# Low halves of 34 weight items moved from GpSimd to VectorE in a two-block transformer kernel

## The edit

The set `alone` holds the numbers of the items whose low half GpSimd makes: 8 + 26 = 34 items, from three items past the first query item to three items past those of the 52 banks. It becomes empty. VectorE then makes these subtractions at the places where its program calls `split_next` (before that a call for an item in `alone` only counted), and GpSimd's calls only count. Loads, rounding and matmuls are as they were.

```diff
-        alone = range(first_table_item - PHEADS + LEAD, first_table_item + CAND_BANKS * TILES // 2 + LEAD)
+        alone = ()
```

## What the kernel has to compute

```python
def peer(xn, w_query, sub_keys, u_tab, v_tab):      # per chunk of 128 tokens
    q = (xc @ w_query).reshape(c, PEER_HEADS, 2, D_HALF)          # 8 heads
    sc = jnp.einsum('chpd,hpkd->chpk', q, sub_keys)               # 128 keys per half
    sv, si = lax.top_k(sc, 16)
    cand = (sv[:, :, 0, :, None] + sv[:, :, 1, None, :]).reshape(c, 8, 256)
    cidx = (si[:, :, 0, :, None] * 128 + si[:, :, 1, None, :]).reshape(c, 8, 256)
    fv, fi = lax.top_k(cand, 16)
    idx = jnp.take_along_axis(cidx, fi, axis=-1)
    g = jax.nn.softmax(fv, axis=-1)
    a = gelu(jnp.einsum('chkd,cd->chk', u_tab[idx], xc))
    return jnp.einsum('chk,chkd->cd', g * a, v_tab[idx])
```

## The kernel as it stood

| what | value |
|---|---|
| time, median of 3 (lowest to highest) | 2427.05 us (2422.41 to 2429.91) |
| the profiled execution: time, span | 2426.96 us, 2425.2 us |
| TensorE busy / VectorE / ScalarE / GpSimd, share of the span | 93% / 64% / 41% / 26% |
| GpSimd's subtractions (L2096) | 34, 162.1 us, mean 4.77 us, from 427.6 to 776.5 us |
| VectorE's subtractions (L1421) | 177, 406.1 us, mean 2.30 us |
| rounding to the high half on ScalarE (L911) | 211, mean 1.91 us |
| load of one item of the expert table, issue to landing | median 6.4 us |

### One profiled run, no edit

One profiled execution on the slowest core, in us unless ns is written; L12 is line 12 of the kernel. 1 busy time (PEld: TensorE's weight loads), 2 busy tenths in 40 slices (PEclk: granted clock), 3 DMA queues, 4 the chain that ended last, 5 costly groups with the idle time before them and its releaser, 6 DMA issues.

```text
span 2425.2 us, 27181 instructions
## 1 busy us (share of the span) xinstructions
PE 2243.8 (93%) x11009; PEld 1923.7 (79%) x11009; DVE 1540.6 (64%) x2270; ACT 985.7 (41%) x1433; POOL 630.7 (26%) x343
## 2 busy tenths in 40 slices
PE   6999998999678899898999999999989767999998
PEld 5756887889678899897988888888868556888887
DVE  3574344899988798884566678888742754332233
ACT  3453333333233798893323333323343444222222
POOL 1000002336665344442233344554020012000000
PEclk9999999999889999999999999999989768999999
DMA  3102233226566799898778889999522102232322
GB/s 146 53 18 73 90 122 111 85 85 214 176 200 192 251 358 346 329 355 288 255 255 299 286 311 377 383 383 384 176 94 87 52 9 78 87 104 87 105 89 85
DMA packets 128413, 453.35 MB, mean 187 GB/s; under 512 B 9504, under 2 KB 58784, under 8 KB 99616
## 3 DMA queue, kind: packets, MB, share of 16 engines
q1 hardware_dynamic: 31536, 225.46, 26.3%
q0 software_dynamic: 36864, 134.23, 15.6%
q10 hardware_dynamic: 59888, 91.92, 10.5%
HBM read 406.22 MB, written 45.35 MB: 186 GB/s over the span
## 4 chain that ended last, share of the span: by engine, by line
PE 68%; DVE 17%; ACT 8%; DMA 4%; issue 2%; POOL 1%; ACTq 0%; DVEq 0%
PE bank L419 21%; PE bank L420 21%; PE bank L421 21%; ACT hot_w L1148 2%; ACT staged L1163 2%; DVE low L1421 2%; ACT high L911 1%; DMA row_squared<-in_u_experts,row_i 1%; DVE hot L1762 1%; PE bank L571 1%; DVE top_i L1633 1%; DVE key_score L1635 1%; DVE top_i L1639 1%; PE bank L439 1%; DVE top_v L1637 1%
## 5 line engine op out<-in xcount | busy, mean ns | idle before, releaser
L1421 DVE TENSOR_TENSOR low<-raw,high 128x2048 fp32r<-128x2048 f32 x177 | 406.1, 2297 | 524.6 <-ACT high L911 523.1
L419 PE MATMUL bank<-xt_high,high 128*128 128x384 f32 (+1 forms) x1736 | 639.5, 368 | 26.2 <-ACT hidden L1103 12.7
L420 PE MATMUL bank<-xt_low,high 128*128 128x384 f32 (+1 forms) x1736 | 625.3, 360 | 0.0
L421 PE MATMUL bank<-xt_high,low 128*128 128x384 f32 (+1 forms) x1736 | 625.1, 360 | 0.0
L911 ACT ACTIVATE high<-raw 128x2048 fp32r<-128x2048 f32 x211 | 401.3, 1911 | 250.3 <-DMA raw<-in_weights 143.2
L419 PEld LDWEIGHTS bank<-xt_high,high 128*128 128x128 f32 x1736 | 330.6, 190 | 67.6 <-issue 38.4
L421 PEld LDWEIGHTS bank<-xt_high,low 128*128 128x128 f32 x1736 | 329.8, 190 | 28.4
L420 PEld LDWEIGHTS bank<-xt_low,high 128*128 128x128 f32 x1736 | 330.7, 190 | 26.9 <-issue 0.2
L419 PE MATMUL bank<-high,weight_high 128*128 128x512 f32 x768 | 300.0, 391 | 0.0
L420 PE MATMUL bank<-low,weight_high 128*128 128x512 f32 x768 | 299.0, 389 | 0.0
L421 PE MATMUL bank<-high,weight_low 128*128 128x512 f32 x768 | 299.0, 389 | 0.0
(11 more groups left out here) (253 smaller groups left out, 3249.0 us busy)
## 6 DMA issues: line engine op xcount, KB each, us to landing
raw<-in_weights SPq DMA_DIRECT2D x83, 1024.0 KB, 4.8
raw<-in_u_tiles SPq DMA_DIRECT2D x64, 1024.0 KB, 6.4
raw<-in_v_experts SPq DMA_DIRECT2D x64, 1024.0 KB, 7.2
expert_gates<-staged ACTq DMA_DIRECT2D x12, 2048.0 KB, 11.5
gate_in<-expert_gates ACTq DMA_DIRECT2D x32, 768.0 KB, 10.7
spilled_hidden<-hidden ACTq DMA_DIRECT2D x23, 768.0 KB, 7.9
hidden<-spilled_hidden ACTq DMA_DIRECT2D x23, 768.0 KB, 10.5
resid<-in_x SPq DMA_DIRECT2D x4, 512.0 KB, 6.6
```

The costliest lines, as they stand in the source:

```text
L419: T.matmul(o, l[0], r[0], start=first, stop=False)
L420: T.matmul(o, l[0], r[1], start=False, stop=False)
L421: return T.matmul(o, l[1], r[0], start=False, stop=last)
L1421: V.tensor_tensor(low_items[n % RING][:, :], raw_items[n % RING][:, :], high_items[n % RING][:, :].bitcast(F32), ALU.subtract).then_inc(*u ...
```

## Timing with the edit

Slower: a run takes 3.5% more time than it did.

The kernel with the change takes 2510.54 us (median; 2509.66 to 2513.01), the kernel before, run beside it, 2424.73 us: ratio 1.0354, 95% interval 1.0339 to 1.0368, so 86 us slower. The profiled execution has a span of 2511.0 us against 2425.2 us.

The account below looks back on a forecast made before the run. The prediction took VectorE to set the pace during key and expert choice; +16 us with the keys and about +40 us over four tiles made +56 us, so 2482 us, range 2450 to 2512.

Parts of the forecast that it names:

- VectorE sets the pace where the change acts, and its delay reaches the end: Key choice and expert gates: VectorE nearly full, TensorE stops 48.8 us for gates; the chain ends near 793 us, delaying everything after.
- The change ends some 45 to 55 us of stretching: VectorE operations slowed beside GpSimd's subtractions return to normal length: 23 us in two groups shown, 45 to 55 us in all.
- Eight subtractions while keys are chosen cost 16 us: Key choice, 430 to 541 us: eight subtractions on VectorE, 18 us, find little idle time and add 16 us.
- About 40 us over four tiles: Expert choice: choosing, then subtractions, then expert rows make a tile 72 to 80 us, the first some 11 us longer: +40 us.
- The eight expert rows: Each tile of the expert stage: VectorE's work on the expert rows after the subtractions was put at 12 us.
- The bursts: VectorE's subtractions after a tile's choice: four items ready, the fifth must wait; five take about 20 us, six about 29 us.
- The first tile grows by some 11 us: First tile of expert choice: it lengthens by some 11 us, part of the roughly 40 us over four tiles.
- The strongest case against: Whole change: 78 us of subtractions paid by 55 us of stretching and some 25 us of waiting, about 2425 us; within 0.3%: 0.05.

## Review

### Why the prediction had the direction and the cause right and the size too small

The forecast was 2482 us, 56 us more than before, in a range from 2450 to 2512 us. The kernel takes 2510.5 us, 86 us more. That the range still held, by 1.5 us, is in part luck.

**The main cause.** Of the 86 us some 16 are plain work: eight more subtractions on VectorE, which has little idle time while the keys are chosen. The other 69 us are lost because VectorE's program reaches the subtractions only when a tile's choice of experts, 36 to 37 us, is done. TensorE uses up its finished items in that time and stands (80 us in all), and then VectorE stands in turn (63 us in front of subtractions while experts are chosen, 5 us before the change), since the next items can only be loaded and rounded as TensorE uses items. With the same 34 subtractions on the same engine, but spread over the choice, the kernel took 2438 us, 72 us less, and TensorE stood 6.8 us for low halves. With 34 independent subtractions of nearly the same size in the places of the changed kernel, for which nothing waits, it took 2442 us. GpSimd's program also issues the loads of the expert rows between its subtractions, but while experts were chosen TensorE never stood for one of its low halves: before the change TensorE's only waits in that stage were the 48.8 us for the gates.

**VectorE sets the pace where the change acts, and its delay reaches the end: right.** The delay was 84.6 us at the start of the one-hot gates and 85.8 us at the end.

**The change ends some 45 to 55 us of stretching: right, a little small.** VectorE's busy time grew by 17.7 us for 78 us of subtractions, so 60 us of stretching ended. A shift of 128 x 128 elements, done four times, which the forecast did not name, gave back 13 us of them: it took 3.45 us each time before and 0.23 us after. In the stage of expert choice VectorE's busy time stayed at 231 us (254 us of stage before, 323 us after). That is why the added work alone came out within 15 us of GpSimd's share: without the 34 subtractions the kernel took 2377 us, with them on GpSimd 2427 us, with nearly equal work on VectorE that nobody waits for 2442 us.

**Eight subtractions while keys are chosen cost 16 us: right.** That stage ended 15.9 us later, VectorE's busy time in it rose by 15.8 us and its idle time stayed at 11 us. With these eight left on GpSimd the kernel took 2494.9 us, 15.6 us under the change.

**About 40 us over four tiles: the term that was mis-sized; it measured 69 us.** The forecast let a tile's choice (37 us), its burst of subtractions and the products with its expert rows follow one another, so that each of the last three tiles takes 72 to 80 us. From one candidate table to the next they took 86.4 and 77.4 us, and the last took 87 us. The choice itself took 36.3 us, nearly as said. Two other lengths were short:

- The eight expert rows were put at 12 us, which no run shows. The trace after has 16.7, 16.7 and 18.1 us: four are there, and the fifth can be fetched only when the first has been used. The trace before could have told it: there the second tile's rows take 16.5 us, of which only 2.8 us are stretching.
- The bursts were put at 20 us (five subtractions) and 29 us (six). They took 23.7 us (in the first tile) and 21.6 us, and 30.4 and 32.1 us. Three items were ready when the choice was done and not four, because the fourth's rounding stands in ScalarE's program behind the GELU of a bank that TensorE had yet to fill. And TensorE, after standing, began at a lower clock (below).

**The first tile grows by some 11 us: it grew by 25.6 us** (43.0 to 68.6 us). The forecast's own lengths, 37 us of choosing and 20 us of subtractions, already give 57 us, 14 us of growth. The choice took 37.0 us, the burst was 3.7 us longer than said, VectorE then waited 3.9 us for the softmax's exponential, which ScalarE runs behind that burst's GELUs, the gates took 0.8 us, and 3.2 us went to the late sixth subtraction and the wait before it. These add up to the 68.6 us.

**The strongest case against (78 us of work paid by stretching and by waits that vanish, 2425 us)** described the work well, but not the coupling. With the subtractions spread over the choice the kernel comes near it, with 2438 us; the 13 us between are about what the key choice loses.

### What to carry to other kernels

An engine that feeds another from a ring has to come to each piece in time, not only to have the time for it. Before moving such work to an engine with a program of its own, look for its longest stretch between two pieces and compare it with what the ring holds at the consumer's pace: here 36 us, and 52 us ahead of the first tile, against three items of 8 to 9 us. From these lengths one would estimate that TensorE stands 9 to 12 us in each of three tiles and 25 to 28 us in the first; it stood 14, 16, 18 and 34 us. Spread the pieces over that stretch, and count as ready only what every engine of the chain can have made while the consumer stands still.

### What the runs showed of the hardware

Beside a subtraction on GpSimd some operations of VectorE took two to five times as long (a product of 1024 elements 5.61 us instead of 1.22 us), and a short one fifteen times. From the kernel before, VectorE and then GpSimd (start, us):

```profile
614.45 2.29 DVE L1720 TENSOR_TENSOR same<-tables,a_f 128x2048 f32<-128x2048 f32 x1
616.77 6.59 DVE L1724 TENSOR_TENSOR same<-same,top_f 128x2048 f32<-128x2048 f32 x1
623.40 2.29 DVE L1729 TENSOR_REDUCE first<-same 128x128 f32<-128x2048 f32 x1
```

```profile
616.37 4.84 POOL L2096 TENSOR_TENSOR low<-raw,high 128x2048 fp32r<-128x2048 f32 x1 [2.78 <-ACT high L911]
623.27 4.62 POOL L2096 TENSOR_TENSOR low<-raw,high 128x2048 fp32r<-128x2048 f32 x1 [2.06 <-ACT high L911]
```

The multiplication with two inputs starts 0.4 us behind GpSimd's subtraction and ends 2.15 us after it, as if its 2.29 us began when the other was done. The reduction with one input runs its 2.29 us right through the next subtraction. The Trainium skill's page "SBUF — State Buffer", section "Who interferes with whom", says that a VectorE instruction with two SBUF inputs and a GpSimd instruction that reads SBUF take turns, the second one blocked until the first is done, and that one with a single input outside the two-port modes is not touched. The trace agrees, with 6.59 us and 2.29 us.

A single input alone does not spare an operation. The shift of 128 x 128 elements has one, and its mean fell from 3450 to 228 ns when GpSimd's subtractions went. The first two shifts, at 567.77 and 610.74 us, ended within 0.1 us of the subtraction on GpSimd that was running (VectorE, before and then after: count, busy us, mean ns, idle before):

```profile
L1709 DVE TENSOR_SCALAR pos_a<-pos 128x128 uint32<-128x128 uint32 x4 | 13.8, 3450 | 0.1
```

```profile
L1709 DVE TENSOR_SCALAR pos_a<-pos 128x128 uint32<-128x128 uint32 x4 | 0.9, 228 | 0.1
```

In which mode VectorE ran it the traces do not show.

TensorE's granted clock was 0.65 from 557 to 606 us, where it stood 34 us, and 0.83 over the expert stage, where it had been 0.91. Behind that stand it began at the lower of its two levels, 1.2 GHz (granted clock 0.50 from 598.0 to 602.6 us), with weight loads of 0.33 us; from 603 to 606 us it ran at 2.4 GHz (1.00), with loads of 0.19 us:

```profile
598.31 0.29 PEld L419 LDWEIGHTS bank<-xt_high,high 128*128 128x128 f32 x1 [34.14 <-DVE low L1421]
...
601.68 0.33 PEld L421 LDWEIGHTS bank<-xt_high,low 128*128 128x128 f32 x1
...
602.84 0.19 PEld L419 LDWEIGHTS bank<-xt_high,high 128*128 128x128 f32 x1
```

With the subtractions spread, the stage's clock was 0.91 again.
